# Second-layer queries as seven block products with tokens stationary, in a two-layer decoder trunk

## What was changed

The queries of both weight blocks (1024 columns) are computed as a 2 by 2 block product with seven products in place of eight. The blocks are 128 tokens by 512 of the inner dimension, and 512 of the inner dimension by 512 columns; tokens are stationary, and 512 weight columns move. VectorE first makes four sums of blocks of x and four sums of blocks of the weights (`add_x_blocks`, `add_w_blocks`), and puts the products together in SBUF (`add_products`). The queries then have tokens on the partitions, and 16 transposes on TensorE turn them into banks 0 and 1, from where the copies of groups 3 to 6 are made as before. Two sums of weights lie in the bias area, so the load of the bias table stands later in the order of loads, and waits for the products. Both query slots of the ring are free after the last product.

```diff
--- before.py
+++ after.py
@@ -187,6 +187,12 @@
                   (acc[:, 0, 512:D], acc[:, 1, 512:D], work[:, 6144:6656], work[:, 6656:7168])]
         v_w_sums = [part.rearrange("p (t n) -> p t n", n=512) for part in
                     (softmax_area[:, 0:2048], softmax_area[:, 2048:4096], nsa_area[:, :])]
+        bias_flat = bias[:, :, :].rearrange("p h k -> p (h k)")
+        q_x_sums = [work[:, 6144 + 512 * n:6656 + 512 * n].rearrange("p (t q) -> p t q", q=P) for n in range(4)]
+        q_w_sums = [part.rearrange("p (t n) -> p t n", n=512) for part in
+                    (bias_flat[:, 0:2048], bias_flat[:, 2048:4096], softmax_area[:, 2048:4096])]
+        q_tok = work[:, 2048:4096].rearrange("p (k n) -> p k n", k=NT)
+        Q_BANKS = (4, 5, 0, 1)
 
         nsa_kT = work[:, 2048:4096].rearrange("p (b k q) -> p b k q", b=2, k=KV)
         nsa_v = work[:, 4096:5120].rearrange("p (b k n) -> p b k n", b=2, k=NT)
@@ -401,8 +407,10 @@
             fixed_freed[0][n] = (proj_ready[0], g)
         for n in (2, 3):
             fixed_freed[0][n] = (v_psum, 5)
-        for n, g in ((0, 2), (1, 5), (2, 7), (5, 9), (6, 11)):
+        for n, g in ((0, 2), (5, 9), (6, 11)):
             fixed_freed[1][n] = (proj_ready[1], g)
+        for n in (1, 2):
+            fixed_freed[1][n] = (v_psum, 10)
         for n in (3, 4):
             fixed_freed[1][n] = (chid_psum, 1)
         for l, uses in enumerate((moba_uses, nsa_uses)):
@@ -641,9 +649,10 @@
                 sp.dma_start(xs[:, tt, :], x_in[0, tt * P:(tt + 1) * P, :]).then_inc(x_loaded[tt], 16)
             for l, uses in enumerate((moba_uses, nsa_uses)):
                 for n, src in enumerate(uses):
-                    if l and n == 6:
+                    if l and n == 7:
                         sp.wait_ge(dist_stored, 16)
                         sp.wait_ge(*freed(bias_before))
+                        sp.wait_ge(v_psum, 10)
                         sp.dma_start(bias[:, :, :], dist_windows()).then_inc(bias_reloaded, 16)
                     if l or n:
                         load_fixed(l, n, src)
@@ -1215,18 +1224,18 @@
                     pe.wait_ge(v_added, (4, 7)[g - 4])
                 project_T(0, g, slot8(u), [tile_cols(2 * part), tile_cols(2 * part + 1)]).then_inc(proj_ready[0], 1)
 
+            def product(b, x_block, w_block):
+
+                for t in range(HALF_K):
+                    last = mm(bank[b][:, :], x_block[:, t, :], w_block[:, t, :], start=t == 0, stop=t == HALF_K - 1)
+                return last
+
+            def x_block(k, tt):
+                return xT[:, HALF_K * k:HALF_K * (k + 1), tt * P:(tt + 1) * P]
+
             def moba_values():
 
                 lo, hi = slot8(2), slot8(3)
-
-                def product(b, x_block, w_block):
-                    for t in range(HALF_K):
-                        last = mm(bank[b][:, :], x_block[:, t, :], w_block[:, t, :], start=t == 0, stop=t == HALF_K - 1)
-                    return last
-
-                def x_block(k, tt):
-                    return xT[:, HALF_K * k:HALF_K * (k + 1), tt * P:(tt + 1) * P]
-
                 proj_bank_free(0, 4)
                 arrived(0, 2)
                 product(0, x_block(0, 0), lo[:, 0:HALF_K, :]).then_inc(v_psum, 1)
@@ -1301,17 +1310,13 @@
                                   start=(t < 2), stop=(t >= KT - 2))
                     last.then_inc(proj_ready[1], 1)
                     return
-                k = g if g < 2 else g - 1
+                k = g - 1
                 part = k % 2
-                use = {0: 0, 1: 1, 2: 2, 3: 5, 4: 6}[k // 2]
+                use = {3: 5, 4: 6}[k // 2]
                 if part == 0:
                     arrived(1, use)
                 w = nsa_slot(slot8, use)
-                if g == 4:
-                    pe.wait_ge(gate_copied, 2)
-                if g < 7:
-                    last = project_T(1, g, w, [tile_cols(2 * part), tile_cols(2 * part + 1)], free=(g == 4))
-                elif part == 0:
+                if part == 0:
                     last = project_T(1, g, w, [tile_cols(0), tile_cols(1)])
                 else:
                     if half or g == 8:
@@ -1348,13 +1353,22 @@
             for b in range(2):
                 last = tr(bank[6][:, b * 16:(b + 1) * 16], pos_rows[:, b, :], ident[0:16, 0:16])
             last.then_inc(cpos_ready, 1)
-            nsa_group(3)
+            lo, hi = [nsa_slot(slot8, n) for n in (1, 2)]
+            arrived(1, 1)
+            product(Q_BANKS[0], x_block(0, 0), lo[:, 0:HALF_K, :]).then_inc(v_psum, 1)
+            product(Q_BANKS[1], x_block(1, 0), lo[:, HALF_K:KT, :])
             pe.wait_ge(gate_copied, 2)
             for tt in range(NT):
                 last = mm(bank[7][:, 3 * HEADS * tt:3 * HEADS * (tt + 1)], gate_halves[0:64 + 3 * HEADS, tt * P:(tt + 1) * P],
                           table("stacked", 64 + 3 * HEADS), start=True, stop=True)
             last.then_inc(gate_tokens, 1)
-            nsa_group(4)
+            arrived(1, 2)
+            pe.wait_ge(v_sums, 2)
+            product(Q_BANKS[2], x_block(1, 1), q_w_sums[2])
+            pe.wait_ge(proj_act[1], 1)
+            product(Q_BANKS[3], q_x_sums[1], q_w_sums[1]).then_inc(v_psum, 1)
+            pe.wait_ge(v_copied, 2)
+            product(Q_BANKS[0], q_x_sums[0], hi[:, 0:HALF_K, :]).then_inc(v_psum, 1)
 
             for b in range(2):
                 arrived(1, 3 + b)
@@ -1365,12 +1379,24 @@
                     last = mm(bank[2][CMP_ROWS * b:CMP_ROWS * (b + 1), 0:CMP_HID], cmp_in[:, b, lp, :], nsa_slot(slot16, 3 + b)[:, lp, :],
                               start=(lp == 0), stop=(lp == 15))
             last.then_inc(chid_psum, 1)
-            nsa_group(5)
+            pe.wait_ge(v_added, 9)
+            product(Q_BANKS[1], q_x_sums[2], q_w_sums[0]).then_inc(v_psum, 1)
             pe.wait_ge(chid_ready, 1)
             for f in range(2):
                 last = tr(bank[3][:, f * P:(f + 1) * P], cmp_hid[:, f * P:(f + 1) * P], ident)
             last.then_inc(chidT_psum, 1)
-            nsa_group(6)
+            product(Q_BANKS[3], q_x_sums[3], hi[:, HALF_K:KT, :]).then_inc(v_psum, 1)
+
+            def turn_queries(g):
+
+                m = 2 * (g - 3)
+                proj_bank_free(1, g)
+                for n in range(2):
+                    for tt in range(NT):
+                        last = tr(bank[g % 2][:, n * SEQ + tt * P:n * SEQ + (tt + 1) * P], q_tok[:, tt, (m + n) * P:(m + n + 1) * P], ident)
+                last.then_inc(proj_ready[1], 1)
+
+            pe.wait_ge(v_added, 13)
             pe.wait_ge(chidT_ready, 1)
 
             for f in range(2):
@@ -1384,6 +1410,9 @@
                         last = mm(bank[5][32 * g:32 * g + N_CMP, hkv * DH:(hkv + 1) * DH],
                                   cmp_hidT[:, f, at:at + N_CMP], cmp_w2[:, 1, f, :], start=(f == 0), stop=(f == 1))
             last.then_inc(ckv_psum, 1)
+            pe.wait_ge(v_added, 14)
+            for g in (3, 4, 5, 6):
+                turn_queries(g)
             nsa_group(7)
             pe.wait_ge(ckv_ready, 1 + GROUP)
             pe.wait_ge(proj_dve[1], 4)
@@ -1811,56 +1840,57 @@
             dve.wait_ge(dist_ready, 1)
             v.tensor_copy(dist_row, bank[6][0:HEADS, 0:BIAS_W]).then_inc(dist_copied, 1)
 
-            def add_x_blocks():
-
-                dve.wait_ge(xT_copied, 2 * NT)
+            def add_x_blocks(n, x_sums):
+
+                dve.wait_ge(xT_copied, 2 * NT * (n + 1))
                 x11, x12, x21, x22 = [xT[:, HALF_K * k:HALF_K * (k + 1), tt * P:(tt + 1) * P] for tt in range(NT) for k in range(2)]
                 v.tensor_tensor(x_sums[2], x11, x21, ALU.subtract)
                 link(v.tensor_tensor(x_sums[0], x21, x22, ALU.add))
                 link(v.tensor_tensor(x_sums[1], x_sums[0], x11, ALU.subtract))
                 v.tensor_tensor(x_sums[3], x12, x_sums[1], ALU.subtract)
 
-            def values_arrived(n):
-
-                u = ring_use["fixed", 0, n, 0]
+            def weights_arrived(l, n):
+
+                u = ring_use["fixed", l, n, 0]
                 dve.wait_ge(loaded[slot_no(u)], loads_through(u))
                 return slot8(u)
 
-            def add_w_blocks():
-
-                lo, hi = values_arrived(2), values_arrived(3)
+            def add_w_blocks(l, n, w_sums, between=None):
+
+                lo, hi = weights_arrived(l, n), weights_arrived(l, n + 1)
                 w11, w21, w12, w22 = [w[:, HALF_K * k:HALF_K * (k + 1), :] for w in (lo, hi) for k in range(2)]
-                link(v.tensor_tensor(v_w_sums[0], w22, w12, ALU.subtract))
+                link(v.tensor_tensor(w_sums[0], w22, w12, ALU.subtract))
                 link(v.tensor_tensor(w12, w12, w11, ALU.subtract))
-                moba_copy(2)
-                link(v.tensor_tensor(v_w_sums[1], w22, w12, ALU.subtract))
-                v.tensor_tensor(v_w_sums[2], w21, v_w_sums[1], ALU.subtract).then_inc(v_sums, 1)
-
-            def add_values():
```

(65 more changed lines are left out.)

## The program it belongs to

```python
def nsa_attention(x, w_in, w_out, pos_k, pos_v, ck_w1, ck_w2, cv_w1, cv_w2, rel_bias):
    B, S, _ = x.shape
    H, Hkv, G, d = N_HEADS, NSA_KV_HEADS, NSA_GROUP, HEAD_DIM      # 16, 4, 4, 64
    proj = x @ w_in                                                # (256, 1024) @ (1024, 2608)
    sizes = [H * d] + [Hkv * d] * 6 + [3 * H]
    q, kc, vc, ks, vs, kw, vw, g = jnp.split(proj, np.cumsum(sizes)[:-1].tolist(), axis=-1)
    ...
    kcmp = compress(kc, pos_k, ck_w1, ck_w2)
    vcmp = compress(vc, pos_v, cv_w1, cv_w2)
    ...   # compressed, selected and window attention, gated sum
    return o @ w_out

for i in range(DEPTH):
    mix = moba_attention(...) if i % 2 == 0 else nsa_attention(...)
    x = layer_norm(DEEPNORM_ALPHA * x + mix, ln_g[i, 0], ln_b[i, 0])
    ffn = grouped_moe(x, router_w, router_b, moe_w_gate[i], moe_w_up[i], moe_w_down[i])
    x = layer_norm(DEEPNORM_ALPHA * x + ffn, ln_g[i, 1], ln_b[i, 1])
```

## The kernel as it stood

| | |
|---|---|
| median of 3 runs | 1209.3 us (1207.87 to 1209.31) |
| profiled execution, time | 1207.55 us |
| profiled execution, span | 1205.7 us |
| granted TensorE clock, mean | 0.935 |
| TensorE busy with matmuls | 1021.0 us, 85% of the span |
| VectorE busy | 310.5 us, 26% |
| ScalarE busy | 183.4 us, 15% |
| bytes by DMA | 449.05 MB, mean 372 GB/s |
| chain that ended last | PE 52%, DMA 42%, DVE 2%, ACT 1% |

### Profiler output for the unedited kernel

How to read it: one execution, slowest core, us unless ns; L and a number is a source line. 1 busy time by engine, 2 the same in 40 slices (tenths; PEclk the granted TensorE clock), 3 DMA queues, 4 the chain that set the end, 5 groups by cost and what they waited for, 6 DMA issues and landing times.

```text
span 1205.7 us, 18281 instructions
## 1 busy us (share of the span) xinstructions
PE 1021.0 (85%) x7610; PEld 565.5 (47%) x7610; DVE 310.5 (26%) x866; ACT 183.4 (15%) x473; POOL 43.3 (4%) x109
## 2 busy tenths in 40 slices
PE   9999999976698975668899999999967798876766
PEld 7586544443343532343678655544523433432432
DVE  2435521321111111111221785403211111111112
ACT  1024210110010000000221563201100010100002
POOL 1001010000000000000100120100000000000000
PEclk9999999998899988889999999999987899978888
DMA  9955899999999999999995308999999999999995
GB/s 354 364 210 192 341 373 418 427 427 427 427 428 428 426 425 429 428 428 422 368 352 214 137 1 316 357 422 425 426 427 428 426 426 428 428 426 428 427 426 236
DMA packets 56851, 449.05 MB, mean 372 GB/s; under 512 B 4643, under 2 KB 11044, under 8 KB 29628
## 3 DMA queue, kind: packets, MB, share of 16 engines
q1 hardware_dynamic: 54752, 442.52, 89.1%
q0 software_dynamic: 1680, 4.88, 1.1%
q10 hardware_dynamic: 332, 0.42, 0.1%
HBM read 446.72 MB, written 1.07 MB: 371 GB/s over the span
## 4 chain that ended last, share of the span: by engine, by line
PE 52%; DMA 42%; DVE 2%; ACT 1%; issue 1%; SPq 1%; DVEq 0%
DMA ring<-in_moe_w_down 16%; PE bank L1010 14%; DMA ring<-in_moe_w_up 11%; DMA ring<-in_moe_w_gate 10%; PE bank L779 7%; DMA bias<-in_moe_w_up 5%; PE bank L857 4%; PE bank L968 4%; PE bank L1074 3%; PE bank L1050 2%; PE bank L1224 2%; PE bank L1089 2%; PE bank L1331 1%; PE bank L1321 1%; PE bank L1061 1%; PE bank L1250 1%
## 5 line engine op out<-in xcount | busy, mean ns | idle before, releaser
L1010 PE MATMUL bank<-ring,work 128*32 128x256 f32 (+1 forms) x2656 | 323.6, 473 | 106.6 <-DMA ring<-in_moe_w_up 36.8
L1010 PEld LDWEIGHTS bank<-ring,work 128*32 128x32 f32 (+1 forms) x2656 | 151.9, 130 | 233.1 <-issue 201.8
L1635 DVE TENSOR_TENSOR work<-work,bank 128x256 f32<-128x256 f32 (+1 forms) x32 | 15.6, 487 | 526.0 <-PE bank L1010 526.0
L1074 PE MATMUL bank<-ring,work 128*32 128x512 f32 x576 | 99.3, 658 | 13.0 <-DMA ring<-in_moe_w_down 8.0
L1010 PE MATMUL bank<-softmax_area,work 128*32 128x256 f32 (+1 forms) x352 | 65.3, 499 | 32.8 <-DMA ring<-in_moe_w_gate 22.2
L779 PE MATMUL bank<-xT,ring 128*128 128x256 f32 x384 | 85.7, 382 | 1.1 <-ACT acc L482 1.1
L1648 DVE TENSOR_TENSOR xs<-xs,bank 128x512 f32<-128x512 f32 x112 | 71.0, 682 | 41.4 <-PE bank L1092 23.2
L779 PEld LDWEIGHTS bank<-xT,ring 128*128 128x128 f32 x384 | 72.1, 190 | 13.3 <-issue 3.8
L1010 PE MATMUL bank<-bias,work 128*32 128x256 f32 (+1 forms) x384 | 77.6, 485 | 0.0
L968 PE MATMUL bank<-work,acc 128*128 128x128 f32 (+1 forms) x448 | 75.5, 323 | 0.0
L968 PEld LDWEIGHTS bank<-work,acc 128*128 128x128 f32 x448 | 66.0, 191 | 16.6 <-issue 11.5
(11 more groups left out here) (286 smaller groups left out, 1128.3 us busy)
## 6 DMA issues: line engine op xcount, KB each, us to landing
ring<-in_moe_w_gate SPq DMA_DIRECT2D x44, 2048.0 KB, 28.7
ring<-in_moe_w_up SPq DMA_DIRECT2D x40, 2048.0 KB, 30.0
ring<-in_moe_w_down SPq DMA_DIRECT2D x36, 2048.0 KB, 29.2
softmax_area<-in_moe_w_down SPq DMA_DIRECT2D x8, 2048.0 KB, 25.8
bias<-in_moe_w_gate SPq DMA_DIRECT2D x6, 2048.0 KB, 33.1
softmax_area<-in_moe_w_up SPq DMA_DIRECT2D x6, 2048.0 KB, 28.5
bias<-in_moe_w_up SPq DMA_DIRECT2D x6, 2048.0 KB, 28.8
bias<-in_moe_w_down SPq DMA_DIRECT2D x6, 2048.0 KB, 33.3
```

Source lines behind the costliest of these rows:

```text
L1010: last = mm(bank[2 + k][row:row + cap, 0:width], xgT_of(group_of[i])[:, t, at + e * cap:at + (e + 1) * cap], w[e](t)[:, part * width:(part ...
L1074: last = mm(bank[5][row:row + CAP_NARROW, :], hidT_narrow[:, m, CAP_NARROW * e:CAP_NARROW * (e + 1)], w[e](m)[:, n * 512:(n + 1) * 512], s ...
```

## On the chip

Run time went up by 0.60%.

The changed kernel takes 1216.36 us (median of 4 runs, 1215.21 to 1217.82) against 1208.8 us before (4 runs, 1207.87 to 1209.31). The ratio is 1.0060, with a 95% interval of 1.0046 to 1.0073: it is slower by 5.6 to 8.8 us. The forecast was 1216.8 us.

A forecast was written before the change was run, and what follows sets the result against it. TensorE was taken as the limit in the second layer's projections. Wait +7.6, matmuls and transposes -2.4, transpose waits +1.5, bank 1 -1.1 and clock +1.9 sum to +7.5 us: forecast 1216.8 us, range 1212.5 to 1220.5.

The forecast's parts named there:

- The wait for bank 0: Second layer's projections: TensorE, ready at 605.4 us, stands still about 7.6 us while VectorE's weight sums precede its copy.
- The clock: TensorE's matmuls behind the gap may run at half pace, costing roughly 1.5 to 2 us (1.9 in the sum).
- The saving of the products: On TensorE, four query groups of 7.14 us (28.5 us) become seven products at 3.43 us (24.0 us).
- The transposes: Sixteen on TensorE at 0.13 us (2.1 us), plus about 1.5 us of waits for copies of the two banks.
- The old wait for bank 1: TensorE's earlier 1.1 us wait for this bank in the second layer's projections goes away.
- The later loads: Bias table and output weights load about 20 to 40 us later; DMA queues almost idle 667 to 720 us absorb it.
- The way not to come out slower: VectorE's sums end before TensorE needs bank 0, leaving saved matmul time: about 1207.5 us; faster 0.03, same 0.04.
- The delay reaches the end: Attention behind the projections is one chain and expert weights wait for its scores, so the +7.5 us reaches the end.

## Review

### Why the prediction was right, and where a term was off

The main cause of the slowdown: VectorE made the sums of the weight blocks, 9.3 us, ahead of its copy of PSUM bank 0, and the next group of matmuls, which makes the gates, could not start without that copy. TensorE stood still for 7.1 us and then ran at half clock for some 5 us. With the copy moved ahead of the weight sums, and nothing else changed, the kernel took 1207.4 us, where the changed one took 1216.36 us. The kernel before took 1209.3 us beside the former and 1208.8 us beside the latter. In the steps, the stage is the second layer's projections, from the end of TensorE's first tiles (the compressed keys and values) to the start of the first group behind the queries.

The steps, one by one:

- **The wait for bank 0** was forecast at 7.6 us, from the landing of the second query weight (600.3 us), four sums of 2.29 us and a copy of 3.34 us. Measured: 7.10 us. The weight landed at 600.9 us in a run that was 1 us later at this point, so 0.4 us earlier against TensorE's work than was forecast. The landing mattered: VectorE had its sums of x done at 599.1 us and waited 1.8 us for the weights. Without that the wait would still have been about 5.3 us (7.10 less 1.8, an estimate).
- **The clock** was forecast to cost 1.5 to 2 us (1.9 in the sum), from matmuls at half pace behind a comparable wait in the first layer's experts. Measured: 2.5 us. The gate group took 3.66 us (1.93 us at full clock), and the first two products 7.70 us from start to start of the next matmul (6.97 us). The granted clock was 0.50 from 614 to 618 us. With seven filler matmuls in the wait, the gate group took 1.93 us again, so the cause is that TensorE had stood still. The Trainium skill, "TensorE: Matmul & The Clock Gate", section "What's actually happening", says that throttled is the default state and that activity releases the throttle, half rate being 1.2 GHz. The traces agree: the granted clock fell to 0.50 while TensorE stood still and came back while it worked, and with the fillers it stayed at 1.00.
- **The saving of the products** was forecast at 4.5 us and was 3.6 us. This is the term that was most mis-sized. The forecast set the full duration of a group, 7.14 us, against the start-to-start time of a product that is followed by another, 3.43 us. From start to start the four groups take 28.06 us (6.98 + 7.07 + 7.01 + 7.00), 0.5 us less than four times 7.14 us. The seven products at full clock take 24.49 us (6.97 + 10.46 + 3.53 + 3.53), 0.5 us more than seven times 3.43 us, as some of them are followed by other matmuls. One product less in eight is worth 3.6 us here, and no more.
- **The transposes** were forecast at 2.1 us, with 1.5 us of waits for the copies. Measured: 3.33 us together (651.89 to 655.22 us in the changed kernel). The two waits read 0.25 us and 0.84 us; the longer one is for the copy on VectorE, which stands behind the copies of the compressed keys and values.
- **The old wait for bank 1** (1.1 us) went, as forecast, because the first products lie in other banks. With the copy of bank 0 ahead of the weight sums it was gone too, so it was not merely covered by the longer wait.
- **The later loads** were forecast to cost nothing. In the kernel before, with the loads alone moved by 39 us, the time was 1209.09 us (ratio 0.9984 to 1.0003).
- **The way not to come out slower** was that VectorE's sums are over before bank 0 is needed, at about 1207.5 us; the forecast's own terms (-2.4, +1.5 and -1.1 us) give 1207.3 us. It did not happen, but with the copy of bank 0 first, which takes the same wait away, the kernel took 1207.4 us.
- **The delay reaches the end.** The stage is 8.35 us longer: +7.10 for the wait, +2.54 for the clock, -3.57 for the products, +3.33 for the transposes, -1.06 for bank 1, together +8.34. The first expert of the second layer starts later by nearly as much (9.2 us, of which 1 us was there before the stage). The total moved by 5.6 to 8.8 us, which holds it.

The forecast of +7.5 us is 0.8 us under the +8.34 us of the terms: the saving of the products was taken 0.9 us too large and the clock's cost 0.6 us too small, while the wait was taken 0.5 us and the transposes 0.3 us too long. These errors partly cancel, and that is luck. That the medians, 7.6 us apart, lie closer still to the forecast is no merit of its terms.

The form itself is sound where the order allows it, but small: with the copy first the stage is 1.36 us shorter than before, by 3.57 us less for products and 1.06 us less for bank 1, with 3.33 us for transposes against it. The whole kernel was then 0.2% faster (ratio 0.9970 to 0.9989).

One thing stays open. The totals of all five kernels with the later loads lie 0.7 to 1.3 us below what their stage says: by the ratios +7.3 us for the changed kernel (stage +8.35), +5.0 us with fillers in the wait (stage +6.2), +8.8 us with the sums alone (stage +9.6), -2.4 us with the copy first (stage -1.4), -0.7 us with the loads alone (stage 0.0). Each gap alone is within the interval of its ratio, four of the five are taken against the same runs of the kernel before, and each stage is read from one execution. The later loads may give some tenths back, but moved alone their interval holds zero, so this isn't shown.

### What to carry to other kernels

When work moves from one engine to another, look at what the receiving engine does next and who waits for it: its total load was 27% here, and all of the loss came from 9.3 us put ahead of a 3.3 us copy that freed a bank. Short work that releases another engine goes first, and long preparation behind it, as late as its own reader allows. A wait of TensorE is counted with the clock that it costs behind it, 7.1 us plus 2.5 us here, and a saving of matmuls is counted from start to start on both sides.

### What the runs showed of the hardware

The clock stood at 1.2 GHz for some 5.4 us of matmuls behind the wait of 7.1 us (2.54 us lost), more than the 3.3 us seen in the kernel before behind a wait of 3.55 us in the first layer's experts. With VectorE's sums added to the kernel before, and a wait of 7.8 us, the gate group took the same 3.65 us. With 6.2 us of filler matmuls in the wait, and 1.50 us of standing still behind them, the granted clock stayed at 1.00. The fillers gave back the clock's part of the loss and not the wait.
